# A hybrid SSD / S5 / mixture-of-experts decoder step on one core: parameters and rotation tables built while the tokens load, four modulation sums in four PSUM banks, the convolution split over three engines, and one z tile ahead of the S5 branch

### Which function is being tuned?

```python
mod = silu(c) @ w_ada + b_ada                # 6 x 1024 values per sequence: sh1, sc1, ...
h = rmsnorm(x, norm1_w) * (1 + sc1) + sh1
z, xbc, dt, u, gates = split(h @ w_in)       # 1024, 1536, 16, 512, 2048 columns
xbc = silu(conv_b + sum_k conv_w[k] * xbc[t - 3 + k])      # 4 taps, causal, per channel
ya = ssd_scan(...) * silu(z) -> norm -> @ w_out_a
yb: x_t = B u_t;  h_t = A h_(t-1) + x_t (complex, diagonal);  y = C h + D u
    out = (gelu(y) @ w_glu[:, :1024]) * sigmoid(gelu(y) @ w_glu[:, 1024:])
x = x + g1 * ((ya * gate_a + out * gate_b) @ w_out)
x = x + g2 * top2_of_16_experts(rmsnorm(x) ...)
```

### What was edited?

What it does, by stage:

- PE turns the parameters right after the first token tile. ACT and DVE do the S5 sine, cosine and exponential between token tiles; their scratch `s5e` now lies in `z_region`. `ada(0)` stands between token tiles 4 and 5.
- The squares are added up by POOL, and PE sums them in one matmul instead of eight.
- The four modulation sums have banks of their own (5, 3, 2, 0). ACT copies them, into two SBUF buffers in turn; DVE adds the bias of the first three at once.
- DVE does the doublings 0 to 2 and half of 3 before the first tile. The discrete values and the B and C blocks move between the first five convolutions. Two of the four calls of the last doubling move behind the last one.
- The first tap is an ACT activation with scale and bias. POOL fills the state columns and copies the tails.
- PE turns the S5 blocks before the last x tile. ACT copies them.
- The tails no longer wait for `da_ok`; ACT's softplus stands behind the store of the tails, the second half of it on DVE (`decay_rates`) behind S5 tile 3. `cb_and_sums` waits for `da_ok` instead.
- One z tile stands ahead of the first `s5_in`; all S5 positions move by one tile.
- The sampled-token recurrence works on real and imaginary part in one add, with fewer waits.
- `cb_and_sums` stands ahead of `glu(0)`; `gated(0)` behind the copies of `acs`.
- SP issues unit 5 before the S5 parameters, the states and the later parameters.

```diff
         def sums_bank(i):
-            return (5, 3)[i % 2] if i < 4 else 6 if i < 11 else 5
+            return (5, 3, 2, 0)[i] if i < 4 else 6 if i < 11 else 5
@@ SP
-                if n == U_U:
+                if n == U_XBC:
                     mixer_parameters()
-                elif n == U_XBC:
                     later_parameters()
@@ POOL
+            for j in range(1, KD):
+                pool.wait_ge(sq_ok, j + 1)
+                ...
+                g.tensor_tensor(sq_acc, sq[:, 0, :] if j == 1 else sq_acc, sq[:, j % 2, :], ALU.add)...
...
+            for j in range(XT):
+                pool.wait_ge(tile_ev, T_XBC + j + 1)
+                g.tensor_copy(tails[:, j, 0:3], row[:, TP:TP + 3])
+                g.tensor_copy(tails[:, j, 3:27]..., srow[:, :, 4:7]).then_inc(tails_ok, 1)
+                if j + 2 < XT:
+                    pool.wait_ge(conv_acc, j + 1)
+                    state_columns(j + 2)
@@ PE, tokens and modulation
-                if j:
-                    square_sum(4, j - 1, j == 1, False)
+                elif j == 4:
+                    ada(0)
+            pe.wait_ge(sq_used, KD)
+            mm(ps[:, 4, 0:T], ones[:], sq_acc, True, True).then_inc(g0_ps, 1)
+            ada(1)
+            ada_turn(0)
+            ada(2)
+            ada_turn(1)
+            ada_turn(2)
+            ada(3)
             ada_turn(3)
@@ PE, behind the x tiles
+                elif t == T_Z - 1:
+                    s5_weights()
-            pe.wait_ge(da_ok, 1)
-            pe.wait_ge(conv_acc, XT)
+            pe.wait_ge(pre_ok, 1)
+            pe.wait_ge(tails_ok, XT)
-            in_at = {(5 * p) // 2: p for p in range(S5P)}
-            out_at = {20: S5P - 2, 22: S5P - 1}
+            in_at = {(5 * p) // 2 + 1: p for p in range(S5P)}
+            out_at = {21: S5P - 2, 23: S5P - 1}
@@ PE, GLU
-            pe.wait_ge(s5f_cp, 1)
-            pe.wait_ge(s5_yev, 5)
+            cb_and_sums()
+            pe.wait_ge(gelu_ok, UT)
+            pe.wait_ge(s5f_cp, 1)
@@ ACT, x tiles
+                    elif j >= 2:
+                        act.wait_ge(tails_ok, j - 1)
+                    act.wait_ge(tile_ev, t + 1)
+                    act.wait_ge(state_ok, j + 1)
+                    f(part(z_r, (j % 2) * 312, 312), row[:, 0:312], ACT.Identity, scale=convw[:, 0, j:j + 1],
+                      bias=convb[:, j:j + 1]).then_inc(tap_ok, 1)
@@ DVE, x tiles
-                link(ts(acc, row[:, 0:312], convw[:, 0, j:j + 1], convb[:, j:j + 1], ALU.mult, ALU.add))
-                link(v.tensor_copy(tails[:, j, 0:3], row[:, TP:TP + 3]))
+            between = {0: discrete_a, 1: discrete_b, 2: lambda: b_blocks(0), 3: lambda: b_blocks(1), 4: c_blocks,
+                       6: lambda: rotated(128, 7, 0, 0), 8: lambda: rotated(128, 7, 64, 0)}
```

More of the change, by code:

```diff
@@ L618, in square_sums, with ada, ada_turn @@
                     square_sum(bank, base + j, j == 0, j == tiles_ - 1)
+            def ada(i):
+                n = ada_unit(i)
+                w = unit_tile(n, KD)
+                wait_unit(n)
+                pe.wait_ge(cT_ok, 1)
+                if i >= 4:
+                    pe.wait_ge(ada_cp, i)
+                elif i == 3:
+                    pe.wait_ge(x_ok, KD)
+                for r in range(2):
+                    for c in range(4):
+                        last = mm(ps[32 * c:32 * c + 32, sums_bank(i), :], cT[:, 4 * r + c, :], w[:, 4 * r + c, :], r == 0, r == 1)
+                last.then_inc(unit_used, 1)
+            def ada_turn(i):
+                pe.wait_ge(ada_cp, i + 1)
+                if i == 0:
+                    pe.wait_ge(cT_ok, 1)
+                elif i == 3:
+                    pe.wait_ge(par_ok, 1)
+                elif i >= 4:
+                    pe.wait_ge(mod_ok, i)
+                    pe.wait_ge(yoff_ok, {4: 1, 5: 2, 6: 3, 7: 4, 8: 5, 9: 6}.get(i, KD))
+                for c in range(4):
+                    last = mm(turned(i, c, c + 1), ada_sum(i)[:, c * P:(c + 1) * P], sel9[:, 0:NC], c == 0, c == 3)
+                last.then_inc(adaT_ps, 1)
             pe.wait_ge(ld_x, 32)
@@ L627, in _ @@
                 last.then_inc(x_ps, 1)
-                if j:
-                    square_sum(4, j - 1, j == 1, False)
[L630 to L666, removed]
+                if j == 0:
+                    pe.wait_ge(ld_par, 16 * 10)
+                    pe.wait_ge(expd, 2)
+                    tr(ps[:, 7, 0:104], prow1[0:104, :])
+                    tr(ps[:, 7, 128:208], prow2[0:80, :])
+                    tr(ps[:, 7, 256:272], prow3[0:16, :]).then_inc(par_ps, 1)
+                elif j == 4:
[8 more added lines that the diff above has]
+            ada(3)
             ada_turn(3)
@@ L694, in tile, with s5_weights @@
                     pe.nop().then_inc(unit_used, 1)
+            def s5_weights():
+                pe.wait_ge(blk5, 2)
+                pe.wait_ge(par_ok, 2)
+                for q in range(2):
+                    for j in range(UT):
+                        last = tr(ps[:, 3 + q, j * P:(j + 1) * P],
+                                  bblk[:, q, 4 * j:4 * j + 4, :].rearrange("p i c -> p (i c)"))
+                    last.then_inc(s5w_ps, 1)
+                for q in range(2):
+                    for j in range(UT):
+                        last = tr(ps[:, 5 + q, j * P:(j + 1) * P], cblk[:, q, j, :])
+                    last.then_inc(s5w_ps, 1)
             for t in range(T_Z):
@@ L705, in _ @@
             last.then_inc(dt_ps, 1)
[L708 to L715, removed]
-                    last = tr(ps[:, 5 + q, j * P:(j + 1) * P], cblk[:, q, j, :])
-                last.then_inc(s5w_ps, 1)
             pe.wait_ge(s5w_ok, 2)
-            pe.wait_ge(da_ok, 1)
-            pe.wait_ge(conv_acc, XT)
+            pe.wait_ge(pre_ok, 1)
+            pe.wait_ge(tails_ok, XT)
             for j in range(XT):
@@ L844, in _ @@
             pe.wait_ge(conv_ok, 2 * XT)
-            for j, step in enumerate((cb_and_sums, lambda: token_major(0), lambda: token_major(1), lambda: token_major(2),
+            cb_and_sums()
+            pe.wait_ge(gelu_ok, UT)
+            pe.wait_ge(s5f_cp, 1)
+            for j, step in enumerate((None, lambda: token_major(0), lambda: token_major(1), lambda: token_major(2),
                                       lambda: chunk_states(0), lambda: chunk_states(1), sample_sums, None)):
@@ L1219, in rsqrt @@
                 f(y, y, ACT.Exp, scale=-0.5).then_inc(rs_ok, 1)
+            sum_copy(0)
             rsqrt(n1v, n1y)
+            for i in range(1, 4):
+                sum_copy(i)
             n_mod = [0]
```

224 lines of the change are left out of this document (136 added, 88 removed).

### What does the profiler show before the change?

How to read it: one execution, slowest core, us unless ns; L and a number is a source line. 1 busy time by engine, 2 the same in 40 slices (tenths; PEclk the granted TensorE clock), 3 DMA queues, 4 the chain that set the end, 5 groups by cost and what they waited for, 6 DMA issues and landing times. The chain is left out here.

```text
span 723.3 us, 8946 instructions
## 1 busy us (share of the span) xinstructions
PE 649.7 (90%) x3371; PEld 401.4 (55%) x3371; DVE 375.3 (52%) x1018; ACT 137.4 (19%) x280; POOL 115.9 (16%) x181
## 2 busy tenths in 40 slices
PE   4989599599999989999988999839999999998994
PEld 2467478376767768666656777622344344343342
DVE  1479999587789913467775221650142243131135
ACT  3231122400100033222230000501110111110103
POOL 1000000087899403100300000000000000000000
PEclk9999799699999999999999999758999999999997
DMA  8989314102333370099938333969999999999941
GB/s 274 381 220 389 140 54 156 33 15 102 117 117 116 117 240 3 2 387 346 368 94 259 116 130 117 394 275 392 430 422 429 423 428 425 424 426 427 428 191 68
DMA packets 64382, 178.58 MB, mean 247 GB/s; under 512 B 9828, under 2 KB 27956, under 8 KB 58192
## 3 DMA queue, kind: packets, MB, share of 16 engines
q1 hardware_dynamic: 56628, 168.48, 60.7%
q10 hardware_dynamic: 6412, 4.77, 2.3%
q0 software_dynamic: 1296, 4.72, 1.7%
HBM read 170.56 MB, written 7.39 MB: 246 GB/s over the span
## 5 line engine op out<-in xcount | busy, mean ns | idle before, releaser
L595 PE MATMUL psum<-projection_region,ring 128*128 128x288 f32 x768 | 200.0, 420 | 13.5 <-ACT projection_region L1168 7.7
L595 PEld LDWEIGHTS psum<-projection_region,ring 128*128 128x128 f32 x768 | 148.6, 196 | 61.9 <-issue 20.6
L595 PE MATMUL psum<-ring,gate_region 128*64 128x512 f32 x400 | 106.8, 604 | 2.4 <-DMA mixer_region<-in_w 1.7
L1457 DVE TENSOR_TENSOR gate_region<-gate_region,psum 128x288 f32<-128x288 f32 (+1 forms) x16 | 12.0, 750 | 171.7 <-PE psum L595 149.4
L1168 ACT ACTIVATE gate_region<-psum 128x512 f32<-128x512 f32 (+2 forms) x65 | 35.8, 564 | 278.6 <-PE psum L595 170.2
L595 PE MATMUL psum<-mixer_region,gate_region 128*64 128x512 f32 x256 | 77.8, 593 | 0.0
L595 PEld LDWEIGHTS psum<-ring,gate_region 128*64 128x64 f32 x400 | 33.7, 139 | 69.6 <-issue 68.4
L1463 DVE SCALAR_TENSOR_TENSOR x_features<-psum,modulation,x_features 128x256 f32<-128x256 f32 x72 | 34.1, 473 | 29.3 <-PE psum L595 29.1
L579 POOL TENSOR_TENSOR gate_region<-group_key 128x1 f32<-128x1 f32 x8 | 1.6, 206 | 254.5 <-DVE gate_region L1989 145.3
L595 PEld LDWEIGHTS psum<-mixer_region,gate_region 128*64 128x64 f32 x256 | 24.2, 137 | 22.1 <-issue 21.7
L1457 DVE TENSOR_TENSOR projection_region<-psum,mixer_region 128x256 f32<-128x256 f32 x64 | 27.1, 423 | 17.5 <-PE psum L595 13.0
(11 more groups left out here) (248 smaller groups left out, 829.9 us busy)
## 6 DMA issues: line engine op xcount, KB each, us to landing
ring<-in_w SPq DMA_DIRECT2D x25, 2048.0 KB, 21.4
mixer_region<-in_w SPq DMA_DIRECT2D x15, 2048.0 KB, 26.1
ring<-in_w_ada SPq DMA_DIRECT2D x12, 2048.0 KB, 9.5
ring<-in_w_in SPq DMA_DIRECT2D x10, 2048.0 KB, 10.4
projection_region<-in_w SPq DMA_DIRECT2D x4, 2048.0 KB, 22.7
tok_region<-in_w SPq DMA_DIRECT2D x4, 1536.0 KB, 25.1
ring<-in_w_glu SPq DMA_DIRECT2D x2, 2048.0 KB, 8.2
ring<-in_w_out_a SPq DMA_DIRECT2D x2, 2048.0 KB, 10.2
```

Of the source, the lines that this page charges most:

```text
L595: return nc.tensor.matmul(out, lhsT, rhs, start=first, stop=last, skip_group_check=True)
L1457: return v.tensor_tensor(out, x, y, op)
```

### How fast was the old version?

| | |
|---|---|
| median of 3 runs | 725.71 us (722.58 to 727.33) |
| the profiled execution | 725.09 us |
| its span (first to last instruction) | 723.3 us, so 1.8 us lie around it |
| PE busy | 649.7 us, 90% |
| DVE, ACT, POOL busy | 375.3, 137.4, 115.9 us |

### What was expected?

DVE was taken as the bound from 43.5 to 120.6 us, PE from 140.0 to 256.5, with the later load at its limit. Terms -5.7 - 8.9 - 11.3 - 1.0 + 1.7 = -25.2 took 725.09 to 699.9 us, range 692.5 to 707.

### Faster or slower?

Run time went down by 3.0%.

The changed kernel takes 704.38 us (median of 4 runs, 703.60 to 708.09), the kernel before, on the same chip, 726.52 (4 runs, 722.58 to 727.98). The ratio is 0.9699, with a 95% interval of 0.9657 to 0.974: 22.1 us or 3% faster. The forecast was 699.9, range 692.5 to 707.0. The profiled execution took 703.6 us (span 701.8), 21.5 less than the one before; the forecast's sum, made against that one, said 25.2 less.

What follows compares the result with a forecast made beforehand.

Steps and rivals of the forecast that it cites:

- First tile: Start of the first x tile: moves from 43.53 to 37.8 us, when weight unit 4 lands; -5.7, bounds -5.7 to 0.
- both ends of the tail: Modulation before the first tile: from unit 3's landing at 31.2, 6.56 us from the last ada product to the tile.
- the squares' leaving PE: Token phase: eight sums on PE become one, listed among reasons that tokens and norm are done in time; no size given.
- x tiles: x tiles: 7.6 us stall goes, two units take 31.8 for 35.0, S5 transposes add 1.9; -8.9 in all.
- The reckoning of DVE's load: x tiles: DVE's busy time falls from 72.3 to 57.5 us, so PE is the bound with 4.5 us spare.
- The rule of the Trainium skill: x tiles: two-input DVE instructions and POOL instructions reading SBUF exclude each other; by it the sum would be 701.9.
- 36 meetings: x tiles: under the skill's rule each of POOL's 36 copies could hold DVE once, 0.18 us each, 6.5 us.
- Behind the x tiles: Join from dt to the first z tile: 8.1 us instead of 19.4; -11.3.
- z, gates and S5: z and gate tiles run faster without the stall before them, -1.0; S5's later end counted 0, bounds 0 to +3.
- GLU: GLU: the reorder brings nothing and the slow stretch moves onto the path at glu(1); +1.7, bounds 0 to +3.
- All the rest shifts: Everything behind the change, through the expert weights' stream, shifts by the whole gain; no loss counted.
- the 2.66 us of the Trainium skill: ACT, token phase: each table switch costs about 2.66 us, not 1.28; first tile 40.6 if nothing hid it, total 702.7.

Runs made afterwards that it cites:

- squares_on_pe: early_ada with the eight sums of squares on PE again between the token tiles and none on POOL; 703.1 us.
- blocks_and_conv_on_dve: Changed kernel with discrete values and B and C blocks ahead of the first convolution, and the convolution undivided on DVE; 703.62 us.
- all_tables_late: blocks_and_conv_on_dve plus doublings 0 to 2 and half of 3 behind the modulation, all last-doubling calls between convolutions; 715.32 us.
- no_z_ahead: Changed kernel with the S5 positions back by one tile, so no z tile ahead of the first S5 input; 707.46 us.
- old_recurrence: Changed kernel with the sampled-token recurrence as before, real and imaginary part apart, eight operations a step; 706.89 us.
- same_again: The changed kernel run once more, unedited, as yardstick; 700.73 us, where it had been 704.38.
- early_ada: Changed kernel with ada(1) ahead of the ones matmul and ada(3) ahead of turn 2; 702.78 us.

### Why was the prediction right, and which steps were off?

The time was inside the range, the sign was the one forecast, and the cause in the x tiles, DVE's tables ahead of the first convolution, is shown by two runs. That the sum came within 3.7 us is in part luck: two terms were off by 2 and 3 us in opposite directions. The steps, from the profiled executions:

- *First tile*, forecast -5.7, measured -4.1. I had put both ends of the tail wrong. The units landed as forecast (unit 3 at 31.1, unit 4 at 37.3), but `ada(3)` started at 34.06, 2.9 us behind the landing. PE's own queue held it back: 2.68 us of waiting for POOL's sum and a product at half clock behind it. The tail from `ada(3)` then took 5.34 us (34.06 to 39.40), not 6.56. Against the kernel before, `ada(3)` came 2.9 us earlier and its tail was 1.2 us shorter; which of the early `ada(0)`, the four banks and ACT's copies gives what, no run shows. I had named the squares' leaving PE as a relief; by squares_on_pe it costs 0.35 to 1.1 us.
- *x tiles*, forecast -8.9, measured -8.4 (68.75 us for 77.1). The mechanism, DVE as the bound, was right. The reckoning of DVE's load put 9.8 us for the split beside 5.0 us for the tables and left 4.5 us spare. The load was the wrong measure: what stalled PE was the time of the first convolution, and PE needs that one only 35 us after the first tile (38.70 to 73.57 in blocks_and_conv_on_dve). blocks_and_conv_on_dve and all_tables_late tell the two apart, 0 and +8.4 us.
- The rule of the Trainium skill (SBUF — State Buffer, "Who interferes with whom") would have cost 2 us through POOL's 36 copies. In this kernel it cost nothing, but the x tiles do not test it on the taps. DVE's taps, and then DVE and POOL in order of time around one convolution (the first DVE rows are B blocks):

```profile
L1535 DVE SCALAR_TENSOR_TENSOR z_region<-projection_region,params,z_region 128x312 f32<-128x312 f32 x36 | 19.6, 544 | 14.3 <-ACT z_region L1213 13.3
```

```profile
74.91 0.20 POOL L555 COPY conv_tails<-projection_region 128x24 f32<-128x24 f32 x1
74.95 0.44 DVE L1529 TENSOR_TENSOR z_region<-gate_region,z_region 64x256 f32<-64x256 f32 x1
...
75.87 1.70 DVE L1535 SCALAR_TENSOR_TENSOR z_region<-projection_region,params,z_region 128x312 f32<-128x312 f32 x3
...
77.63 0.46 POOL L543 COPY projection_region<-conv_state 128x24 f32<-128x24 f32 x1 [2.53 <-DVE z_region L1535]
```

  DVE's taps took 544 ns as in the earlier trace rows, but none of the 36 copies overlaps one: POOL copies the tails while ACT does the first tap, and fills the state columns when the taps are done. I had priced 36 meetings, and no copy met a tap. 21 copies ran beside other DVE operations, and there it is the copies that are longer, 0.33 us in the mean for the 0.20 of the fifteen that ran alone. DVE had room as well, being idle for 14.3 us ahead of its taps. In the token phase the slowdown is there, in small operations (above), and in S5 as in the earlier trace rows.
- *Behind the x tiles*, forecast -11.3, measured -11.15 (8.2 us for 19.35), with dt at 5.09 for 4.3 and the wait 0.58 for 1.0. The z tile is worth 3.7 us (tails to the gates' end 118.45 us, in no_z_ahead 122.18), not the 1.6 of the wait alone, because it keeps the clock up.
- *z, gates and S5*, forecast -1.0, measured -0.6. DVE was ready 0.96 us before PE; forecast 0. The recurrence took 12.45 us for 15.1.
- *GLU*, forecast +1.7, measured -0.3. That the reorder brings nothing was right. The failed step is where the slow clock falls: I put it behind the wait, on the path. It fell into `glu(0)`, where it is covered, without any wait before it. In no_z_ahead and old_recurrence it fell where forecast, for +2.35 and +1.7. The rows of before could not tell which of the two products it would be, and the wait alone does not tell either: `glu(1)` ran at 4.15 us behind waits of 2.46 to 2.71 us in six profiles.
- *All the rest shifts*, the step that cost most: of -24.5 at `glu(1)` -21.5 is left. In the first profile about 0.4 us goes in the SSD scan (78.85 us for 78.42), 0.4 around the router, and 2.2 from the last expert weights on, 0.6 of them in the DMA and 1.6 in the clock. In same_again it is 2.9 us, 1.7 of them between the scan and the last weights, 1.1 in the DMA and none in the clock behind them. The windows showed the expert stage with PE busy nearly all the time and the DMA share at 1.01; I took from this that the whole rest shifts, and gave that term no loss. Both profiles of the changed kernel show about 3 us; what causes them is not settled, since they are lost at different places.
- On table loads, the 2.66 us of the Trainium skill (ScalarE: Activation LUTs, "What ACT_TABLE_LOAD costs") again does not agree: load at 243.32 for 1.28, next activation at 244.62.

The terms: -4.1 - 8.4 - 11.15 - 0.6 - 0.3 + 3.0 = -21.5. The errors had both signs and left 3.7 us: four terms gave 1.6, 0.5, 0.15 and 0.4 us less than forecast, the GLU 2.0 more, and 3.0 were lost where I had put nothing.

### What carries over to other kernels?

When an engine that feeds another stalls it, look for the moment of its first delivery before its load: here moving 8 us of table work ahead of that moment gave all of the gain in the x tiles, and splitting the work over three engines nothing. A wait of PE of 2 to 4 us was often, not always, followed by slow products: 1.6 us more behind 3.1, 1.7 and 2.35 behind 3.93 and 4.40, nothing behind the 2.46 to 2.71 ahead of `glu(1)`. So work that keeps PE going (eight small sums, a tile ahead) can be worth more than the wait it fills. Judge steps of 1 to 4 us by marks in the trace, since medians of the same kernel lay 3.7 apart, look at a second profile before you explain such a step, and follow each gain to the end of the program.

### What did the runs show that I had not expected?

- `glu(0)` ran at a granted clock of 0.71 though PE had not waited in the 4.7 us before it (busy 4.7 of 4.7, with matmuls of 16 to 128 columns), and `glu(1)` at full clock though PE had waited 2.71. In no_z_ahead and old_recurrence the two were the other way round, with the same matmuls ahead of `glu(0)`.
- With early_ada's order, moving work off a PE that was waiting went with slower products: `ada(3)` took 1.92 us with the squares on PE, and 3.47 and 3.64 without them, behind waits of 3.10 and 3.25.
- PE waited for state loads in the scan in each profile (longest wait 0.9 to 2.9 us), the DMA share being 1.0 to 1.1 there, and the length of the scan varied by 4 us between kernels. Neither the place nor the length of that wait alone tells which: behind 2.43 us at 342.6 same_again had a clock of 0.87 up to 356, behind 2.48 at 341.4 squares_on_pe had 0.56 up to 357.
